# A two-model chain with an eight-expert layer: GpSimd takes four (in the last expert two) of an expert's 42 lower-part subtractions

## The chip, the cores and the metric

One Trainium2 chip, one NeuronCore. The metric is the device time of one execution in microseconds. Three runs of the kernel before gave 2406.98, 2408.78 and 2412.73 us.

## The reference, cut to what matters

256 tokens of width 1024 in float32 pass through a two-layer model whose second layer ends in a mixture of experts, and then through a second two-layer model. The change touches only the experts:

```python
def swiglu(h, w_gu, w_down):
    g, u = jnp.split(h @ w_gu, 2, axis=-1)
    return (jax.nn.silu(g) * u) @ w_down

def moe_ffn(h, router, w_gu, w_down):        # 8 experts, 2 per token
    logits = (h @ router).astype(jnp.float32)
    top_val, top_idx = lax.top_k(logits, TOP_K)
    ...
    for e in range(N_EXPERTS):
        out = out + gate[..., e:e + 1] * swiglu(h, w_gu[e], w_down[e])
```

An expert's `w_gu` is 1024 x 7168 and its `w_down` 3584 x 1024, all float32.

## The kernel before

**Products in three parts.** TensorE computes a float32 product from rounded operands (type fp32r). Each operand is split in a high part (ScalarE copies it into an fp32r tensor) and a lower part (VectorE subtracts the high part from the original). A product is then high by high, high by low and low by high.

**Pieces, slots and units.** The weights of an expert come as 21 pieces of 2048 KB, each by one DMA of SyncE's queue into one of three slots (`slots`, a ring; `NSLOT` is 3). A piece is cut into two units of 128 x 2048 elements, so an expert has 42 units, numbered l = 0 to 41 here; units 2k and 2k+1 are of one piece. Units 0 to 27 belong to the gate and up weights (`w_gu`), 28 to 41 to `w_down`. For each unit `Units.split_hi` (ScalarE, the tile `uh_moe_w`) waits for the landing and for TensorE to have used unit n - 3, because the buffers of the high and lower parts are three units deep. `Units.split_lo` (VectorE, the tile `ul_moe_w`) waits for the high part:

```python
    def split_lo(self, e, n):
        u, S = self.units[n], self.S
        s = self.place(u)
        e.wait_ge(*S.a.at((self.name, "hi", n)))
        e.tensor_tensor(self.view(self.lo, n), u.raw(s.t), self.view(self.hi, n).bitcast(F32), ALU.subtract).then_inc(*self.low_signal(n).up((self.name, "lo", n)))
        if u.last and not u.home:
            self.slots.leave(u.key, self.low_signal(n))
```

`u.last` holds for the second unit of a piece (odd l). Its lower part is what frees the slot, and SyncE issues the DMA of the piece three further on when that is done. `low_signal(n)` is GpSimd's signal for the units in `on_gpsimd`, and VectorE's otherwise.

**TensorE** takes the units in order (`use_tensor`): it waits once, ahead of a unit's first matmul, for its lower part, and issues 12 matmuls with 512 columns. After units 5, 9, 13, 17, 21, 25 and 28 it also transposes four blocks of the hidden rows (`hrow`, line 138), and while the next expert's tokens come in (`coming`, units 29 to 34) those of `Xrow`.

**The order of work** is written out by hand. `round_vector` issues, for each n, the lower part of unit n and then the work beside unit n - 2 (`AHEAD` is 2): `hidden_vector` (`ehTl`), the product `hrow`, the tokens of the next expert (`HT`, `XGl`), the sum `Y`. `round_scalar` does the same with the high parts. In the last expert VectorE also adds what the experts 0 to 6 made to X: `come_back_vector`, called four times, beside units 12, 14, 16 and 18, so ahead of the lower parts of 15, 17, 19 and 21. Each call waits for the landing of a gather.

**GpSimd's program** (`gpsimd` in `experts`) scatters the tokens to the experts' rows, then for each expert fetches the rows of the expert after next (`Xrow`) and writes the expert's result out (`moe_made<-HT`). After expert 6's result has landed it issues four gathers (line 188) into `Yrow`, of which two are tiles named `HT` in the trace. The fourth waits for the first `come_back_vector`.

**Names in rows.** Line 147 is the helper of every tensor_tensor, 141 of every activation, 134 of every matmul, 138 of transposes, 182 of DMAs, 155 of scalar_tensor_tensor. `XGh` and `XGl` are the high and lower parts of an expert's tokens, `ehTh` and `ehTl` those of the hidden values.

Of the kernel before, what the change touches and what calls it, by code (L numbers as in the profile page):

```python
# [23 lines left out]
NE = 8  # L24
# [2483 lines left out]
def experts(c):  # L2508
# [5 lines left out]
    M = c.moe = Stage(c, "moe")  # L2514
# [35 lines left out]
    def units_of(rest):  # L2550
        out = []
        for x in range(NE):
            for j in range(7):
                for p_ in range(2):
                    for k0 in (0, 4):
                        key = ("moe", x, j, p_)
                        out.append(Unit(key, (KC, 512), slice(k0, k0 + 4), slice(0, 512), k0 > 0, raw_place if key == RAW and not rest else None))
            out += down_units(("moe", x), 28)
        return out

    U = Units(M, "w", units_of(False), 2048, buffers=[c.put(at, f"u{n}_moe_w", [128, 3, 2048], R32) for n, at in (("h", 16.5), ("l", 74.5))])
    EARLY = 1
    slots_again = c.ring("slots_again", c.slot, "again_weights")
    U2 = Units(again, "w", units_of(True), 2048, None, slots_again, (U.hi, U.lo))
    NU, PER = len(U), 42
    dbanks, ubanks = c.pool(range(6, 8)), c.pool(range(6))

    def at(n):
# [49 lines left out]
    def gather_vector(e, S, blk, x, step):  # L2618
        if step == 0 and placed(S, x):
            e.wait_ge(*M.v.at("pos"))  # L2620
            if x:
                e.wait_ge(*S.t.at(("XG", x - 1, 4)))
            for hf in range(2):
                e.tensor_scalar(Pe[:, hf, :], K["iota"][:, blk * CAP:blk * CAP + 128], pos[:, hf, x:x + 1], ALU.is_equal, sel[:, hf, x:x + 1], ALU.mult).then_inc(*S.v.up(("Pe", x)))
        if step == 2 and (S is again or x == NE - 1):
            ps = c.psum.of((S.name, "PT", x))
            e.wait_ge(*S.t.at(("PT", x)))
            if x > 1 and S is again:
                e.wait_ge(*S.t.at(("put", x - 2)))
            e.tensor_copy(PT[x % 2][:, :, :].rearrange("p h t -> p (h t)"), ps.t[:, 0:256]).then_inc(*S.v.up(("PT", x)))  # L2630
            c.psum.leave((S.name, "PT", x), S.v)
        if step in (3, 4):
            k0 = 4 * (step - 3)
            ps = c.psum.of((S.name, "XG", x, k0))
            e.wait_ge(*S.t.at(("XG", x, k0)))
            if x:
                e.wait_ge(*S.v.at(("XGl", x - 1, 4)))
            else:
                e.wait_ge(*M.t.at("logits"))
            for k in range(k0, k0 + 4):  # L2640
                e.tensor_scalar(XGf[:, k, :], ps.t[:, (k - k0) * 128:(k - k0 + 1) * 128], s1[:, k:k + 1], ALU.mult, s2[:, k:k + 1], ALU.add).then_inc(*S.v.up(("XGf", x, k0)))
            c.psum.leave((S.name, "XG", x, k0), S.v)
        if step == 5:
            for k0 in (0, 4):
                low_rows_vector(e, S, x, k0)
# [142 lines left out]
    def use_vector(e, S, n):  # L2788
        x, l = at(n)
        if l == 4 and x and S is again:  # L2790
            low_sum_vector(e, S, x - 1)
        if l < 28:
            j = l // 4
            if l % 4 == 1 and j:
                hidden_vector(e, S, x, j - 1)
            if l % 4 == 3:
                ps = c.psum.of((S.name, "row", x, j, 1))
                e.wait_ge(*S.t.at(("row", x, j, 1)))
                e.wait_ge(*S.a.at(("silu", x, j)))
                e.tensor_tensor(hrow[j % 2][:, :], hrow[j % 2][:, :], ps.t[:, :], ALU.mult).then_inc(*S.v.up(("h", x, j)))  # L2800
                c.psum.leave((S.name, "row", x, j, 1), S.v)
            if l == 7 and x and S is again:
                put_vector(e, S, x - 1)
            if S is M and x == NE - 1 and l in COMING_BACK:
                come_back_vector(e, COMING_BACK.index(l))
            return
        if l == 28:
            hidden_vector(e, S, x, 6)
        if l == PER - 1 and (x < NE - 1 or S is again):
            summed_vector(e, S, x)  # L2810
# [25 lines left out]
    def coming(n):  # L2836

        x, l = at(n)
        return (x + 1, l - 29) if 29 <= l < 35 and x + 1 < NE else None
# [22 lines left out]

    def round_vector(e, S, W, blk, begun):
        for n in range(NU + AHEAD):
            if (EARLY + 1 if S is M else 0) <= n < NU:
                W.split_lo(e, n)
            if n == AHEAD - 1:
                begun(e)
            if n == AHEAD and S is M:
                shared_vector(e)  # L2870
            if n >= AHEAD:
                use_vector(e, S, n - AHEAD)
                if coming(n - AHEAD):
                    gather_vector(e, S, blk, *coming(n - AHEAD))
# [139 lines left out]
    def gpsimd(e):  # L3014
        before.wait_for(e, "end")
        e.memset(rw[:, :, :], 0.0).then_inc(*M.g.up("rw"))
        e.wait_ge(*M.g.at("rw"))
        e.dma_start(rw[:, :, 0:NE], io["moe_router"][0].rearrange("(k p) e -> p k e", p=128)).then_inc(*router_landed.up("router"))
        e.dma_start(place[:, :], c.cn["place"]).then_inc(*place_landed.up("place"))
        e.dma_start(fn[:, :], io["final_norm"].partition_broadcast(128)).then_inc(*norm_landed.up("norm"))  # L3020
        e.wait_ge(*c.zeroed.at("zeroed"))
        e.wait_ge(*M.v.at("to"))
        for i in range(4):
            e.scatter_rows(c.sent[:, :], to[:, i:i + 1], xn[:, i % 2, :]).then_inc(*sent_landed.up("sent"))
        e.wait_ge(*sent_landed.at("sent"))

        def fetch(x):
            if x > 1:
                e.wait_ge(*M.t.at(("XG", x - 1, 4)))
            e.dma_start(Xrow[:, :], c.sent[x * CAP:(x + 1) * CAP, :]).then_inc(*xrow_landed.up(("xrow", x)))  # L3030

        fetch(1)
        for x in range(NE - 1):
            if x + 2 < NE:
                fetch(x + 2)
            e.wait_ge(*M.v.at(("Y", x, 1)))
            e.dma_start(c.made[x * CAP:(x + 1) * CAP, :], Y).then_inc(*made_landed.up(("made", x)))
        e.wait_ge(*made_landed.at(("made", NE - 2)))
        e.wait_ge(*M.v.at("fro"))
        e.wait_ge(*M.v.at(("XGl", NE - 1, 4)))  # L3040
        e.wait_ge(*M.t.at(("XG", NE - 1, 4)))
        for i in range(4):
            if i > 2:
                e.wait_ge(*M.v.at(("back", i - 3)))
            e.gather_rows(Yrow[i % 3][:, :] if i % 3 else Yrow[0], c.made[:, :], fro[:, i:i + 1]).then_inc(*yrow_landed[i % 3].up(("yrow", i)))
        M.g.mark("end")
        again.g.mark("end")
# [56 lines left out]
    def vector(e):  # L3104
        norm_vector(c, e, M, 1)
        before.wait_for(e, "end")
        turned_half(e, M, M.v, True)
        round_vector(e, M, U, 0, routed_vector)
        begun = M.v.n

        def last_put():
            M.v.n = begun
            summed_vector(e, M, NE - 1)
            low_sum_vector(e, M, NE - 1)
            put_vector(e, M, NE - 1)
            M.v.mark("end")

        with second(e, [again.v], last_put):
            last_put()
            M.wait_for(e, "end")  # L3120
            round_vector(e, again, U2, 1, lambda e: [gather_vector(e, again, 1, 0, s) for s in range(6)])
            low_sum_vector(e, again, NE - 1)
            put_vector(e, again, NE - 1)
        again.v.mark("end")
        e.wait_ge(*norm_landed.at("norm"))
        for h in range(2):
            e.wait_ge(*again.a.at(("rst", h)))
            e.scalar_tensor_tensor(X[:, h, :], X[:, h, :], c.rst[:, h:h + 1], fn[:, :], ALU.mult, ALU.mult).then_inc(*again.v.up(("X", h)))
# [994 lines left out]
def program(nc, io, cn, out):  # L4123
    c = Kit(nc, io, cn, out)
    stages = [first(c), hybrid(c), dense(c), mamba(c), experts(c)] + [layer(c, l) for l in range(2)]
    x_out = c.event_signal("out_landed", 16)
    last = stages[-1].result
# [91 lines left out]
```

## Time and profile before

| | us |
|---|---|
| median of three runs | 2408.78 |
| lowest, highest | 2406.98, 2412.73 |
| the profiled execution's own time | 2405.78 |
| its span, first to last instruction | 2404.0 |
| TensorE (PE) busy | 2297.5 (96% of the span) |
| VectorE (DVE) busy | 1947.7 (81%) |
| ScalarE (ACT) busy | 1455.3 (61%) |
| GpSimd (POOL) busy | 251.6 (10%) |

The busy times are of one profiled execution. They are averages over many stages; the experts run from 663 us to 1626 us of the span, some 120 us each. PE and PEld are TensorE's matmuls and weight loads, SP is SyncE, whose rows are DMA issues.

### The profile page before, as it was taken

Reading aid. Unit: us, or ns where it says so; the run is one execution under the profiler, and the core shown is the slowest. Engines: PE = TensorE matmul, PEld = TensorE weight load, DVE = VectorE, ACT = ScalarE, POOL = GpSimd, SP = SyncE. Lnnn points to the kernel's source line nnn. Section 1 sums busy time; section 2 is a strip of 40 time slices with the busy share of each in tenths; the row PEclk is TensorE's granted clock in tenths of the full one; section 3 lists DMA queues with packets and bytes.
Section 4 is the critical chain, followed back from the end, with each engine's and each line's share of the span. In section 5 each row is a group of like instructions: output and inputs, shape, how many; then the busy total and the mean of one; then the engine's idle time right before and its main releaser. Section 6 shows DMA issues by size and latency. Waiting matters only on the chain.

```text
span 2404.0 us, 32442 instructions
## 1 busy us (share of the span) xinstructions
PE 2297.5 (96%) x13637; PEld 2011.0 (84%) x13637; DVE 1947.7 (81%) x2190; ACT 1455.3 (61%) x1665; POOL 251.6 (10%) x306
## 2 busy tenths in 40 slices
PE   5998999999999999999999999998999999999998
PEld 4876998888778888888888888787988998988997
DVE  6868878898689898999898999987667866867874
ACT  3344443677577777777777777765556555555562
POOL 1100111111010000000000000102401211421210
PEclk7998999999999999999999999999999999999999
DMA  9764888644589999999999999985323554315451
GB/s 335 235 208 149 289 298 315 252 155 158 185 327 365 384 366 390 369 391 367 386 367 385 372 385 356 404 311 194 106 88 141 210 210 158 106 71 171 180 210 70
DMA packets 146804, 626.31 MB, mean 261 GB/s; under 512 B 19128, under 2 KB 33818, under 8 KB 125146
## 3 DMA queue, kind: packets, MB, share of 16 engines
q1 hardware_dynamic: 125968, 554.39, 61.6%
q0 software_dynamic: 19600, 69.37, 8.0%
q8 instruction: 109, 1.79, 0.3%
q10 hardware_dynamic: 1082, 0.40, 0.1%
q14 instruction: 45, 0.37, 0.0%
HBM read 613.08 MB, written 11.04 MB: 260 GB/s over the span
## 4 chain that ended last, share of the span: by engine, by line
PE 73%; DVE 16%; ACT 4%; DMA 4%; issue 2%; POOL 0%; PEldq 0%; SPq 0%; PEld 0%; ACTq 0%; POOLq 0%; DVEq 0%
PE ps L134 71%; DVE ul_moe_w L147 4%; DMA slots<-in_moe_w_gu 2%; PE ps L138 2%; ACT uh_moe_w L141 1%; DVE eb L147 1%; DMA slots<-in_hyb_mod_w 1%; DVE HT L152 1%; DVE ul_ssm_w L147 1%; DVE gate L155 1%; DVE ul_in L147 1%; DVE xn L155 1%; ACT xn L141 0%; DVE xn L152 0%; DVE XGl L147 0%
## 5 line engine op out<-in xcount | busy, mean ns | idle before, releaser
L147 DVE TENSOR_TENSOR ul_moe_w<-slots,uh_moe_w 128x2048 fp32r<-128x2048 f32 x334 | 760.3, 2289 | 90.9 <-ACT uh_moe_w L141 90.1
L141 ACT ACTIVATE uh_moe_w<-slots 128x2048 fp32r<-128x2048 f32 x334 | 640.8, 1923 | 179.1 <-PE ps L134 128.0
L134 PE MATMUL ps<-uh_moe_w,XGh 128*128 128x512 f32 x896 | 354.8, 396 | 7.7 <-DVE ul_moe_w L147 6.5
L134 PE MATMUL ps<-uh_moe_w,XGl 128*128 128x512 f32 x896 | 349.4, 390 | 0.0
L134 PE MATMUL ps<-ul_moe_w,XGh 128*128 128x512 f32 x896 | 349.1, 390 | 0.0
L147 DVE TENSOR_TENSOR ul_ffn<-slots,uh_ffn 128x2048 fp32r<-128x2048 f32 x64 | 145.8, 2291 | 79.3 <-ACT uh_ffn L141 79.3
L134 PEld LDWEIGHTS ps<-uh_moe_w,XGh 128*128 128x128 f32 x896 | 168.3, 188 | 46.9 <-DVE ul_moe_w L147 13.1
L134 PE MATMUL ps<-HTf,uh_ffn 128*128 128x256 f32 x704 | 199.4, 283 | 2.0 <-DVE HTlf L147 2.0
L134 PE MATMUL ps<-HTf,ul_ffn 128*128 128x256 f32 x704 | 199.2, 283 | 0.0
L134 PE MATMUL ps<-HTlf,uh_ffn 128*128 128x256 f32 x704 | 199.2, 283 | 0.0
L134 PEld LDWEIGHTS ps<-uh_moe_w,XGl 128*128 128x128 f32 x896 | 168.2, 188 | 35.7
L134 PEld LDWEIGHTS ps<-ul_moe_w,XGh 128*128 128x128 f32 x896 | 168.4, 188 | 33.2
L134 PE MATMUL ps<-uh_moe_w,ehTh 128*128 128x512 f32 x448 | 177.4, 396 | 1.5 <-DVE ul_moe_w L147 1.5
L134 PE MATMUL ps<-ul_moe_w,ehTh 128*128 128x512 f32 x448 | 174.4, 389 | 0.0
L141 ACT ACTIVATE uh_ffn<-slots 128x2048 fp32r<-128x2048 f32 x66 | 125.8, 1915 | 72.3 <-PE ps L134 70.7
L134 PE MATMUL ps<-uh_moe_w,ehTl 128*128 128x512 f32 x448 | 138.2, 390 | 0.0
L134 PEld LDWEIGHTS ps<-HTf,uh_ffn 128*128 128x128 f32 x704 | 135.2, 192 | 2.4 <-DVE HTlf L147 2.4
L134 PEld LDWEIGHTS ps<-HTlf,uh_ffn 128*128 128x128 f32 x704 | 135.2, 192 | 0.0
L134 PEld LDWEIGHTS ps<-HTf,ul_ffn 128*128 128x128 f32 x704 | 135.2, 192 | 0.0
L134 PE MATMUL ps<-HTm,uh_in 128*128 128x256 f32 (+1 forms) x336 | 100.2, 298 | 6.5 <-DVE gcv L155 3.8
L141 ACT ACTIVATE uh_dense_w<-slots 128x2048 fp32r<-128x2048 f32 x33 | 63.0, 1917 | 66.3 <-PE ps L134 66.3
L134 PEld LDWEIGHTS ps<-uh_moe_w,ehTh 128*128 128x128 f32 x448 | 84.1, 188 | 21.2 <-DVE ul_moe_w L147 4.5
(557 smaller groups left out, 5366.4 us busy)
## 6 DMA issues: line engine op xcount, KB each, us to landing
slots<-in_moe_w_gu SPq DMA_DIRECT2D x111, 2048.0 KB, 9.7
slots<-in_moe_w_down SPq DMA_DIRECT2D x56, 2048.0 KB, 9.4
slots<-in_w_up SPq DMA_DIRECT2D x20, 2048.0 KB, 8.5
slots<-in_w_in SPq DMA_DIRECT2D x14, 2048.0 KB, 8.3
slots<-in_dense_w_gu SPq DMA_DIRECT2D x10, 2048.0 KB, 10.7
slots<-in_ssm_w_in SPq DMA_DIRECT2D x10, 2048.0 KB, 10.2
slots<-in_w_down SPq DMA_DIRECT2D x10, 2048.0 KB, 7.8
slots<-in_dense_w_down SPq DMA_DIRECT2D x5, 2048.0 KB, 11.4
```

Source lines behind the costliest of these rows:

```text
L134: return self.e.matmul(o, lhsT, rhs, start=start, stop=stop, skip_group_check=skip) if self.e else DONE
L138: return self.e.transpose(o, i, ident[0:n, 0:n]) if self.e else DONE
L141: return self.e.activation(o, i, f, **kw) if self.e else DONE
L147: return self.e.tensor_tensor(o, a, b, op) if self.e else DONE
L152: return self.e.tensor_scalar(o, a, s1, None, op0) if op1 is None else self.e.tensor_scalar(o, a, s1, s2, op0, op1)
L155: return self.e.scalar_tensor_tensor(o, a, s, b, op0, op1) if self.e else DONE
```

## The change

From expert 1 on the lower parts of the units 7, 13, 21 and 27 of an expert are computed by GpSimd; in the last expert (7) those of units 7 and 13 only. These are 26 units. All are second units of their piece. VectorE skips them. GpSimd's program waits for VectorE's lower part of the unit before, then for the high part, and subtracts. Expert 0 and the overflow round stay as they were.

```diff
+    SHARED = (7, 13, 21, 27)
+    U.on_gpsimd = tuple(x * 42 + l for x in range(1, NE) for l in SHARED[:2 if x == NE - 1 else 4])
...
     def round_vector(e, S, W, blk, begun):
         for n in range(NU + AHEAD):
-            if (EARLY + 1 if S is M else 0) <= n < NU:
+            if (EARLY + 1 if S is M else 0) <= n < NU and n not in W.on_gpsimd:
                 W.split_lo(e, n)
...
+        def shared_low(e, n):
+            e.wait_ge(*M.v.at(("w", "lo", n - 1)))
+            U.split_lo(e, n)
+
         fetch(1)
         for x in range(NE - 1):
+            if x:
+                for l in SHARED:
+                    shared_low(e, x * PER + l)
             if x + 2 < NE:
                 fetch(x + 2)
             e.wait_ge(*M.v.at(("Y", x, 1)))
             e.dma_start(c.made[x * CAP:(x + 1) * CAP, :], Y).then_inc(*made_landed.up(("made", x)))
+        for l in SHARED[:2]:
+            shared_low(e, (NE - 1) * PER + l)
         e.wait_ge(*made_landed.at(("made", NE - 2)))
         e.wait_ge(*M.v.at("fro"))
         e.wait_ge(*M.v.at(("XGl", NE - 1, 4)))
```

How it moves the instructions. On GpSimd, at the end of the experts, the program before has (`Xrow` and `moe_made` are the fetches and the results, the line 188 rows the four gathers):

```order
L182 DMA Xrow<-moe_sent 128x1024
L182 DMA moe_made<-HT 128x1024 x2
L188 DMA HT<-moe_made,efro 128x1024
L188 DMA Yrow<-moe_made,efro 128x1024 x2
L188 DMA HT<-moe_made,efro 128x1024
L179 MEMSET uh_in 128x512
```

and now, at the same place:

```order
L182 DMA Xrow<-moe_sent 128x1024
L182 DMA moe_made<-HT 128x1024
L147 TENSOR_TENSOR ul_moe_w<-slots,uh_moe_w 128x2048 x4
L182 DMA moe_made<-HT 128x1024
L147 TENSOR_TENSOR ul_moe_w<-slots,uh_moe_w 128x2048 x2
L188 DMA HT<-moe_made,efro 128x1024
L188 DMA Yrow<-moe_made,efro 128x1024 x2
L188 DMA HT<-moe_made,efro 128x1024
```

Expert 6's four subtractions stand ahead of its result, and the last expert's two, of units 7 and 13, stand between that result and the gathers.

On VectorE, the beginning of such an expert before, from the sum `Y` (`HT<-ps,gate`) of the expert before it on:

```order
L147 TENSOR_TENSOR HT<-ps,gate 128x512 x2
L147 TENSOR_TENSOR ul_moe_w<-slots,uh_moe_w 128x2048 x4
L147 TENSOR_TENSOR hrow<-hrow,ps 128x512
L147 TENSOR_TENSOR ul_moe_w<-slots,uh_moe_w 128x2048 x2
L147 TENSOR_TENSOR ehTl<-ps,ehTh 128x512
L147 TENSOR_TENSOR ul_moe_w<-slots,uh_moe_w 128x2048 x2
L147 TENSOR_TENSOR hrow<-hrow,ps 128x512
```

and now:

```order
L147 TENSOR_TENSOR HT<-ps,gate 128x512 x2
L147 TENSOR_TENSOR ul_moe_w<-slots,uh_moe_w 128x2048 x4
L147 TENSOR_TENSOR hrow<-hrow,ps 128x512
L147 TENSOR_TENSOR ul_moe_w<-slots,uh_moe_w 128x2048
L147 TENSOR_TENSOR ehTl<-ps,ehTh 128x512
L147 TENSOR_TENSOR ul_moe_w<-slots,uh_moe_w 128x2048 x2
L147 TENSOR_TENSOR hrow<-hrow,ps 128x512
```

Unit 7's subtraction has left the pair of units 6 and 7; what stood behind it, `ehTl`, now follows unit 6. Nothing else moves on VectorE, and TensorE's and ScalarE's orders are the same.

## Rows read from the trace of the kernel before

**Rows 1.** The page: its first line and TensorE's row of part 1.
```profile
span 2404.0 us, 32442 instructions
...
PE 2297.5 (96%) x13637; PEld 2011.0 (84%) x13637; DVE 1947.7 (81%) x2190; ACT 1455.3 (61%) x1665; POOL 251.6 (10%) x306
```

**Rows 2.** Stretches of experts 0, 3 and 7; columns: us, busy times, PEclk, DMA share, GB/s.
```profile
663.00:786.40 123.40, 119.90 (x541) 98.00 (x542) 110.20 (x93) 90.23 (x60) 8.29 (x6) 1.00 0.91 349
...
1025.70:1145.50 119.80, 118.97 (x541) 97.91 (x539) 107.76 (x69) 88.31 (x58) 1.07 (x2) 1.00 0.97 379
...
1505.00:1625.80 120.80, 119.57 (x533) 96.62 (x531) 106.29 (x62) 83.71 (x54) 9.98 (x5) 1.00 0.88 349
```

**Rows 3.** TensorE's waits in 786:1626: total us, times, longest.
```profile
PE ps L134 <- DVE ul_moe_w L147: 4.9, 12, 1.0
```

**Rows 4.** Timeline 1800:1816, all engines: start us, us, instruction, idle before.
```profile
1804.66 1.91 ACT L141 ACTIVATE uh_ffn<-slots 128x2048 fp32r<-128x2048 f32 x1
1804.79 1.23 DVE L147 TENSOR_TENSOR ul_out<-slots,uh_out 128x1024 fp32r<-128x1024 f32 x1 [1.55 <-ACT uh_out L141]
...
1806.65 4.62 POOL L147 TENSOR_TENSOR ul_ffn<-slots,uh_ffn 128x2048 fp32r<-128x2048 f32 x1 [10.49 <-ACT uh_ffn L141]
1806.99 1.42 DVE L147 TENSOR_TENSOR mixTl<-ps,mixTh 128x256 fp32r<-128x256 f32 x4 [0.97 <-ACT mixTh L141]
...
1808.76 4.72 DVE L147 TENSOR_TENSOR ul_out<-slots,uh_out 128x1024 fp32r<-128x1024 f32 x2 [0.36 <-ACT uh_out L141]
```

**Rows 5.** Timeline of expert 3: units 12 to 14, first matmuls of 13 and 14.
```profile
1056.47 4.56 DVE L147 TENSOR_TENSOR ul_moe_w<-slots,uh_moe_w 128x2048 fp32r<-128x2048 f32 x2
...
1061.55 2.29 DVE L147 TENSOR_TENSOR ul_moe_w<-slots,uh_moe_w 128x2048 fp32r<-128x2048 f32 x1
...
1062.02 0.39 PE L134 MATMUL ps<-uh_moe_w,XGh 128*128 128x512 f32 x1
...
1065.10 0.48 PE L134 MATMUL ps<-uh_moe_w,XGh 128*128 128x512 f32 x1
```

**Rows 6.** Expert 3, unit 27: VectorE's lower part and TensorE's first matmul.
```profile
1098.24 2.29 DVE L147 TENSOR_TENSOR ul_moe_w<-slots,uh_moe_w 128x2048 fp32r<-128x2048 f32 x1 [0.32 <-ACT uh_moe_w L141]
...
1101.99 0.39 PE L134 MATMUL ps<-uh_moe_w,XGh 128*128 128x512 f32 x1
```

**Rows 7.** Lower parts of units 6 and 7, first matmul of 7: experts 2, 3.
```profile
921.01 4.50 DVE L147 TENSOR_TENSOR ul_moe_w<-slots,uh_moe_w 128x2048 fp32r<-128x2048 f32 x2 [0.84 <-ACT uh_moe_w L141]
...
926.20 0.39 PE L134 MATMUL ps<-uh_moe_w,XGh 128*128 128x512 f32 x1
...
1039.72 4.50 DVE L147 TENSOR_TENSOR ul_moe_w<-slots,uh_moe_w 128x2048 fp32r<-128x2048 f32 x2 [0.80 <-ACT uh_moe_w L141]
...
1045.23 0.39 PE L134 MATMUL ps<-uh_moe_w,XGh 128*128 128x512 f32 x1
```

**Rows 8.** Last expert, VectorE: units 6 and 7; units 12 and 13; the first come_back_vector.
```profile
1519.05 4.49 DVE L147 TENSOR_TENSOR ul_moe_w<-slots,uh_moe_w 128x2048 fp32r<-128x2048 f32 x2 [0.89 <-ACT uh_moe_w L141]
...
1536.46 4.49 DVE L147 TENSOR_TENSOR ul_moe_w<-slots,uh_moe_w 128x2048 fp32r<-128x2048 f32 x2 [1.40 <-ACT uh_moe_w L141]
...
1544.84 1.28 DVE L155 SCALAR_TENSOR_TENSOR X<-HT,eshare,X 128x1024 f32<-128x1024 f32 x1
```

**Rows 9.** GpSimd's timeline: the first gather.
```profile
1520.36 1.86 POOL L188 DMA_INDIRECT HT<-moe_made,efro x1 [11.64 <-DMA moe_made<-HT]
```

**Rows 10.** DMA issues in 1519:1522.4: the first gather; last number: us to landing.
```profile
HT<-moe_made,efro POOLq DMA_INDIRECT x1, 11.4
```

**Rows 11.** A piece's DMA in 1061:1062 and in 1560:1562; last number: us to landing.
```profile
slots<-in_moe_w_gu SPq DMA_DIRECT2D x1, 2048.0 KB, 9.8
...
slots<-in_moe_w_gu SPq DMA_DIRECT2D x1, 2048.0 KB, 7.6
```

**Rows 12.** The stretches behind the experts, columns as in rows 2.
```profile
1626.00:1636.00 10.00, 2.55 (x8) 1.34 (x8) 7.55 (x10) 5.70 (x11) 0.00 (x0) 0.84 1.03 382
1636.00:1650.00 14.00, 13.37 (x98) 12.67 (x99) 7.55 (x11) 7.71 (x14) 6.41 (x16) 0.87 0.73 254
```

## The prediction

> **What bounds the kernel now.** I read the page first: TensorE is busy for 96% of the span [rows 1], so time can be won only where it waits. The change touches the experts alone, so I cut the trace into experts. Expert 3 has TensorE busy for 118.97 of 119.80 us and the last for 119.57 of 120.80, at the full granted clock, while VectorE is busy for 107.76 and 106.29 and the weight DMAs hold 97% and 88% of the DMA engines [rows 2]. TensorE's own waits say what relief can be worth: over experts 1 to 7 it waited for VectorE's lower parts 12 times, 4.9 us in total [rows 3]. Nothing in this stage can give back more than about 5 us. VectorE is loaded, but it is not the bound.
>
> What remains is how much room a lower part has. A high part starts when TensorE leaves the unit three back, a lower part follows it, and TensorE wants it two units later. In rows: the lower parts of units 12 and 13 of expert 3 end at 1056.47 + 4.56 = 1061.03 and TensorE starts unit 13 at 1062.02, so **0.99 us** of room [rows 5]. The trace has the same room (0.98 or 0.99) at unit 13 and at unit 21 of experts 1 to 6. Unit 27, with transposes ahead of it, has 1101.99 - 1100.53 = **1.46 us** [rows 6]. Unit 7 has 926.20 - 925.51 = 0.69 us in expert 2 and 1045.23 - 1044.22 = 1.01 in expert 3, the mean **0.85**, which is also about the mean over experts 1 to 6 [rows 7].
>
> **The change, part by part.** *Taken from VectorE:* 26 subtractions of 2.29 us [rows 6], 59.5 us of its busy time. VectorE mostly had idle time there, and the four shared units of an expert are not where TensorE waited, so this is worth nothing; the ends are 0 and the 4.9 us of rows 3, and I take 0.
>
> *Given to GpSimd:* the same form, 128x2048 from a slot and a high part, took 4.62 us on GpSimd, which started 1806.65 - 1806.57 = 0.08 us after ScalarE's end [rows 4]. That is 2.33 us more than VectorE's 2.29, and VectorE also starts a subtraction up to 0.08 us before its last one ends. TensorE starts 0.06 us or so after the lower part it waited for. Lateness per unit, for TensorE, on the times of rows 5 to 7:
> - unit 13: VectorE ends unit 12 at 1058.76; GpSimd 1058.84 to 1063.46; TensorE at 1063.52 instead of 1062.02: **1.50 us**. Unit 21 the same.
> - unit 27: the high part is ready 0.04 before 1098.24; GpSimd 1098.28 to 1102.90; TensorE 1102.96 instead of 1101.99: **0.97 us**.
> - unit 7: VectorE ends unit 6 at 923.30 (expert 2) and 1042.02 (expert 3); GpSimd ends 4.70 later, TensorE is late by 1.86 and 1.55: mean **1.70 us**.
>
> TensorE has no idle time in which it could make this up: the high part of unit n + 3 waits for its end of unit n, so everything moves along. Per expert 1.70 + 1.50 + 1.50 + 0.97 = 5.67 us, for experts 1 to 6 **34.0 us**.
>
> *What the later end delays besides.* (a) VectorE's next lower part. Rows 4 show a VectorE subtraction with two SBUF inputs issued at 1808.76, while GpSimd's ran: alone it takes 1.23 us, and here the pair took 4.72, which puts the first one's end near 1812.35, 1.1 us after GpSimd's end. It stood still until GpSimd was done, while four with a PSUM input in the same stretch kept 0.35 us each. The Trainium skill, page "SBUF — State Buffer", section "Who interferes with whom", states it so: the second of the two to issue blocks fully. Here unit 14's lower part starts at GpSimd's end, 1063.46 instead of 1061.55, 1.9 us later, with TensorE's start of it 1.5 us later; unit 14 had 1.26 us of room (TensorE at 1065.10, lower part done at 1063.84 [rows 5]), so 0.8 is left: 0 us, as long as GpSimd does start first. It does, since the wait for unit 12's lower part is made for this and VectorE's next operand is ready only 2.7 us after. (b) The slot. It comes free 2.4 us later and TensorE wants the piece 1.5 us later. A piece took 9.8 us to land behind the one before it and 7.6 where the queue was shorter [rows 11]: the later issue mostly shortens the queueing. Ends: 0, and 0.9 us at each of the 20 units 7, 13 and 21, 18 us. I take 0, because 2.2 us of queueing are there to absorb 0.9. (c) GpSimd's own queue. `Xrow` and `moe_made` of experts 1 to 6 wait for later events than unit 27's and unit 2's, and don't move.
>
> *The last expert.* Here the queue does matter. The gathers now stand behind units 7 and 13. Unit 7: VectorE ends unit 6 at 1521.34, so GpSimd ends at 1526.04 and TensorE is 1.6 us late. VectorE had idled 1.40 us ahead of unit 12 [rows 8], waiting for its high part, which takes in most of that; I let it end unit 12 some 0.4 us after the 1538.75 of before, and GpSimd is done with unit 13 at 1539.2 + 4.70 = 1543.9. Then the first gather issues, at 1544.2 instead of 1520.36 [rows 9], and lands 11.4 us later [rows 10], at 1555.6. VectorE's first `come_back_vector` ran at 1544.84 [rows 8] and now runs at 1555.7, **10.9 us** later. Queued behind it on VectorE are the lower parts of units 15 and on; unit 15's had only 0.06 us of room, so TensorE is 10.9 us late there, the latenesses of units 7 and 13 included. The other gathers are issued a few microseconds behind the first or wait for the first `come_back_vector`, and their users move along by 10.9; I take nothing for them. Bounds: the weight queue runs dry during the stall, and the gather may land sooner in the proportion of rows 11, after 11.4 x 7.6 / 9.8 = 8.8 us (8.3 for the expert); or unit 13 ends later by its room, 1 to 2 us (12.7).
>
> *The clock.* TensorE would idle for some 9 us ahead of unit 15. Where it was busy for 2.55 of 10 us the granted clock averaged 0.84, and still 0.87 in the next 14 us [rows 12], so it fell from 2.4 to 1.2 GHz for about 3.2 and 3.6 us. Behind the stall that is 1.8 us of lost work at most, while VectorE is again the slower one through unit 22, so between 0 and 1.8 us: I take 0.5.
>
> **Sum:** 34.0 + 10.9 + 0.5 = 45.4 us on the profiled execution's 2405.8, so 2451.2. The median of the runs shown lies 3.0 above that execution: **about 2454 us**, 1.9% slower.
>
> How solid is the 4.62? The Trainium skill, page "Perfetto Trace Analysis", section "GPSIMD Engine Instruction", says that a GpSimd span in a profile is unreliable. Rows 4 check it from outside: the blocked VectorE subtraction ended where GpSimd's recorded end plus its own time puts it, to 0.15 us. If the true end were 0.15 us earlier each time, the sum would be 4 us less.
>
> **The rivals.** A difference below 0.2% (5 us) is what a measurement of this kernel can't tell from no change.
> 1. *The late slots come through.* The DMA engines are held for 97% in expert 3 [rows 2], which speaks for it; the 7.6 us landing speaks against. 18 us more: 2472. Chance 0.13.
> 2. *The gathers don't stall VectorE*, because they land at once in an emptied queue, or TensorE catches up: only about 3.2 of the 10.9 us are left, 2446. Chance 0.12.
> 3. *The clock falls at the small waits too.* The Trainium skill, page "TensorE: Matmul & The Clock Gate", section "A second HAM failure mode: psum-queue depth-cycling", tells of short idles between groups of matmuls that make the clock swing. In expert 0 TensorE lacked 3.5 of 123.4 us and the clock stayed 1.00 [rows 2]. Price by rows 12: up to 1.8 us at each of 26 waits, 47 us, so 2501. Chance 0.03.
> 4. *Faster.* The deciding point is GpSimd's time against 2.29 plus the room. If its part were done within about 3.2 us, TensorE would not wait at units 13, 21 and 27, VectorE's relief would remove part of the 4.9 us of rows 3, and with gathers that still land in time the kernel comes to about 2405. Rows 4, with 4.62 us, speak against it. Chance 0.02.
> 5. *The stage is DMA-bound and takes the lateness in.* Then the weights would come at the same pace as before and the change would cost only what TensorE's idle time can't hold. That idle time is 0.83 us in expert 3 [rows 2], so this has little to stand on; 2412. Chance 0.02.
>
> **How the numbers follow.** The forecast has 0.68; its own range, from the bounds of the last expert, the clock and the handovers, is 2444 to 2460. The range that holds 8 in 10 also reaches towards rival 1, where part of the 18 us may come: 2440 to 2470. Faster by over 0.2%: 0.02; within 0.2%: 0.02 (of rival 5); slower: 0.96.
>
> **What would show it.** In the changed profile: GpSimd has 26 more subtractions of about 4.6 us; TensorE's waits show some 26 for `ul_moe_w` of GpSimd with about 1.5 us each, 1.0 at unit 27; experts 1 to 6 take about 125 us each; GpSimd's first gather issues just after unit 13's subtraction, and VectorE waits for it for some 9 us ahead of the first `come_back_vector`; VectorE's busy time is lower by some 60 us less what it stands blocked. The prediction is wrong if GpSimd's subtractions take under 3.5 or over 5.5 us, if ScalarE's waits for weight DMAs grow from before, or if the last expert takes as long as the others.

## The result, and the profile after

The changed kernel takes **2455.26 us**, median of 4 runs (2451.58 to 2464.06); the kernel before 2410.37, median of 4. The ratio is 1.0194, with an interval of 1.0171 to 1.0217: about 45 us, or 1.9%, slower. The profiled execution of the change is the longest of its four, 2464.06 us; a second profiled one, of the first experiment, took 2454.57. First, from the page: the span and the busy times.

```profile
span 2462.3 us, 32468 instructions
...
PE 2316.0 (94%) x13637; PEld 2015.4 (82%) x13637; DVE 1927.8 (78%) x2164; ACT 1455.0 (59%) x1665; POOL 370.5 (15%) x332
```

VectorE lost 26 subtractions of 2.29 us, 59.5 us of work, and its busy time fell by 19.9 only [rows 1]. Of the other 40 us some 36 are in 26 subtractions of its own, one behind each of GpSimd's, which took 2.87 to 4.09 us instead of 2.29: there it stood blocked inside its own instructions. The group of GpSimd's lower parts (busy us, mean ns of one | idle before):

```profile
L147 POOL TENSOR_TENSOR ul_moe_w<-slots,uh_moe_w 128x2048 fp32r<-128x2048 f32 x26 | 119.7, 4603 | 389.6 <-DVE ul_moe_w L147 293.2 <-ACT uh_moe_w L141 96.4
```

Expert 3, the last expert, and 10 us inside the last (columns as in [rows 2]):

```profile
1046.50:1172.70 126.20, 120.54 (x540) 97.84 (x541) 105.92 (x65) 88.60 (x58) 19.53 (x6) 1.00 0.93 358
1554.40:1687.10 132.70, 123.59 (x532) 99.85 (x532) 105.43 (x60) 83.61 (x54) 17.34 (x7) 0.96 0.82 312
...
1610.00:1620.00 10.00, 10.00 (x40) 8.05 (x40) 9.21 (x7) 4.49 (x4) 0.00 (x0) 0.83 0.99 415
```

Expert 3 takes 6.4 us more than before, with TensorE busy for 5.66 us less than the stretch instead of 0.83 [rows 2]; its clock stays full. The last takes 11.9 more, and there the clock was lower. The waits in the experts 1 to 7 (total us, times, longest) say for whom:

```profile
ACT uh_moe_w L141 <- DMA slots<-in_moe_w_gu: 40.9, 29, 3.8
...
PE ps L134 <- POOL ul_moe_w L147: 33.0, 26, 1.7
...
PE ps L134 <- DVE ul_moe_w L147: 11.4, 12, 6.5
```

TensorE waits 26 times for GpSimd, once for each shared unit. Its waits for VectorE come to 4.9 us again beside the new 6.5 us one, as in [rows 3]. The timeline of expert 3 around its unit 13 shows one of the 26:

```profile
1080.01 2.29 DVE L147 TENSOR_TENSOR ul_moe_w<-slots,uh_moe_w 128x2048 fp32r<-128x2048 f32 x1 [0.75 <-ACT uh_moe_w L141]
...
1082.39 4.61 POOL L147 TENSOR_TENSOR ul_moe_w<-slots,uh_moe_w 128x2048 fp32r<-128x2048 f32 x1 [13.81 <-DVE ul_moe_w L147]
...
1083.04 0.69 DVE L147 TENSOR_TENSOR hrow<-hrow,ps 128x512 f32<-128x512 f32 x1 [0.74 <-PE ps L134]
...
1085.06 4.09 DVE L147 TENSOR_TENSOR ul_moe_w<-slots,uh_moe_w 128x2048 fp32r<-128x2048 f32 x1 [1.33 <-ACT uh_moe_w L141]
...
1087.06 0.50 PE L134 MATMUL ps<-uh_moe_w,XGh 128*128 128x512 f32 x1 [1.33 <-POOL ul_moe_w L147]
1087.40 0.40 PE L134 MATMUL ps<-ul_moe_w,XGh 128*128 128x512 f32 x1
```

Read it as a chain. VectorE's lower part of unit 12 ends at 1082.30, GpSimd starts 0.09 us later and ends at 1087.00, and TensorE starts unit 13 0.06 after that. VectorE's lower part of unit 14 issued at 1085.06 and lasted 4.09 us instead of 2.29: it ended at 1089.15, 2.15 after GpSimd's end, so it stood until GpSimd was nearly done. VectorE's `hrow`, which has one of its inputs in PSUM, ran inside GpSimd's time in its usual 0.69 us.

The last expert, from the timelines of GpSimd, VectorE and TensorE:

```profile
1590.45 4.61 POOL L147 TENSOR_TENSOR ul_moe_w<-slots,uh_moe_w 128x2048 fp32r<-128x2048 f32 x1 [13.83 <-DVE ul_moe_w L147]
1595.21 2.88 POOL L188 DMA_INDIRECT HT<-moe_made,efro  x1 [0.16 <-issue]
...
1593.12 4.09 DVE L147 TENSOR_TENSOR ul_moe_w<-slots,uh_moe_w 128x2048 fp32r<-128x2048 f32 x1 [1.33 <-ACT uh_moe_w L141]
1604.26 1.28 DVE L155 SCALAR_TENSOR_TENSOR X<-HT,eshare,X 128x1024 f32<-128x1024 f32 x1 [7.06 <-DMA HT<-moe_made,efro]
1605.46 2.28 DVE L147 TENSOR_TENSOR ul_moe_w<-slots,uh_moe_w 128x2048 fp32r<-128x2048 f32 x1
...
1607.80 0.79 PE L134 MATMUL ps<-uh_moe_w,XGh 128*128 128x512 f32 x1 [6.49 <-DVE ul_moe_w L147]
1608.39 0.63 PE L134 MATMUL ps<-ul_moe_w,XGh 128*128 128x512 f32 x1
```

The first gather issues behind unit 13's subtraction, VectorE stands 7.06 us in front of its first `come_back_vector`, unit 15's lower part is queued behind that, and TensorE waits 6.49 us. Its matmuls then take 0.63 us instead of 0.39, until 1613.1: the clock had fallen to 1.2 GHz, which is the 0.83 in the stretch above. The gather's landing, from the DMA issues of 1594:1596 (last number: us to landing):

```profile
HT<-moe_made,efro POOLq DMA_INDIRECT x1, 9.0
```

The clock fell once more in this profile, at the beginning of the last expert, behind a wait for the expert's first piece (TensorE's timeline, and the stretch behind the wait, columns as in [rows 2]):

```profile
1554.37 0.50 PE L134 MATMUL ps<-uh_moe_w,XGh 128*128 128x512 f32 x1 [1.94 <-DVE ul_moe_w L147]
...
1554.40:1560.00 5.60, 5.60 (x18) 4.44 (x19) 5.51 (x4) 2.90 (x2) 0.58 (x1) 0.70 0.77 269
```

The granted clock averaged 0.70 in these 5.6 us, 1.2 GHz for some 3.4 us of them, and the last expert's first unit took 1.7 us longer. In e_after, where TensorE does not wait at that place, the clock stayed full until the stall.

### The profile page after: what moved, and what is told of

Its sections match the earlier page's. It is cut to its first block, busy times and chain, and to the rows that moved or that the text cites. A ratio compares the mean times of both kernels' runs of the same rounds, so it can differ in the third digit from the quotient of the medians.

```text
span 2462.3 us, 32468 instructions
## 1 busy us (share of the span) xinstructions
PE 2316.0 (94%) x13637; PEld 2015.4 (82%) x13637; DVE 1927.8 (78%) x2164; ACT 1455.0 (59%) x1665; POOL 370.5 (15%) x332
## 4 chain that ended last, share of the span: by engine, by line
PE 60%; DVE 18%; DMA 8%; ACT 7%; POOL 5%; issue 2%; SPq 0%; POOLq 0%; ACTq 0%; DVEq 0%
PE ps L134 58%; DVE ul_moe_w L147 6%; DMA slots<-in_moe_w_gu 5%; POOL ul_moe_w L147 5%; ACT uh_moe_w L141 4%; PE ps L138 2%; DMA slots<-in_moe_w_down 1%; DVE eb L147 1%; DVE HT L152 1%; DMA slots<-in_hyb_mod_w 1%; DVE ul_ssm_w L147 1%; ACT xn L141 1%; DVE gate L155 1%; DVE xn L152 1%; DVE xn L155 0%
## 5 line engine op out<-in xcount | busy, mean ns | idle before, releaser
L147 DVE TENSOR_TENSOR ul_moe_w<-slots,uh_moe_w 128x2048 fp32r<-128x2048 f32 x308 | 736.2, 2407 | 126.9 <-ACT uh_moe_w L141 126.5
L147 POOL TENSOR_TENSOR ul_moe_w<-slots,uh_moe_w 128x2048 fp32r<-128x2048 f32 x26 | 119.7, 4603 | 389.6 <-DVE ul_moe_w L147 293.2
```

Of the source, the lines that this page charges most:

```text
L147: return self.e.tensor_tensor(o, a, b, op) if self.e else DONE
```

## The experiments

Each kernel's stage is read from its one profiled execution, between TensorE's first matmuls of the experts, as the difference to before: 718.6 us for experts 1 to 6 and 120.8 for the last [rows 2, and 786.4 for the start of expert 1]. Each group of runs has its own runs of the kernel before: 2408.02 us for the first four rows, 2410.74 for the next four, 2408.44 for the last two.

| kernel | median us | ratio (interval) | experts 1 to 6 | last expert |
|---|---|---|---|---|
| e_after | 2456.47 | 1.0200 (1.0180 to 1.0220) | +40.1 | +9.2 |
| e_gathers_first | 2454.85 | 1.0183 (1.0160 to 1.0205) | +40.7 | +2.6 |
| e_not_last | 2448.43 | 1.0160 (1.0138 to 1.0182) | +39.3 | +1.9 |
| e_last_only | 2417.93 | 1.0044 (1.0028 to 1.0059) | +0.3 | +8.4 |
| e_twice | 2446.18 | 1.0148 (1.0134 to 1.0162) | +37.1 | +3.9 |
| e_twice_free | 2450.84 | 1.0157 (1.0138 to 1.0175) | +40.5 | +3.3 |
| e_half | 2431.08 | 1.0085 (1.0066 to 1.0104) | +17.7 | 0.0 |
| e_half37 | 2449.13 | 1.0159 (1.0142 to 1.0176) | +32.7 | +1.5 |
| e_quarter | 2415.11 | 1.0023 (1.0007 to 1.0039) | +7.0 | +1.1 |
| e_only33 | 2416.40 | 1.0043 (1.0028 to 1.0059) | +10.0 | +2.2 |

In e_not_last, e_half37, e_quarter and e_only33 nothing is edited in the last expert, and it is still 1.1 to 2.2 us longer: differences of up to some 2 us between two profiles are not to be read as an effect of an edit.

**e_after: the change once more**, without an edit.

> The change again, as the mark for the other three. The sum of the prediction gives 45 us over the kernel before. Its first profile showed the experts 52.8 us longer and the rest of the program 5.4 us longer, the latter without any edit there, so the medians should come out 42 to 50 us apart.

The same result, 48.4 us over before. In its profiled execution the stage is 49.3 us longer; TensorE's lateness at each shared unit, as the mean of the six experts, is the same as in the first profile within 0.1 us.

**e_gathers_first: the gathers ahead of unit 13's lower part.**

```diff
-        for l in SHARED[:2]:
-            shared_low(e, (NE - 1) * PER + l)
+        shared_low(e, (NE - 1) * PER + SHARED[0])
...
             if i > 2:
+                shared_low(e, (NE - 1) * PER + SHARED[1])
                 e.wait_ge(*M.v.at(("back", i - 3)))
```

> All 26 units stay with GpSimd, but in the last expert the first three gathers are issued between unit 7 and unit 13, and the fourth behind unit 13. Theory (the stall of the last expert is GpSimd's queue order): the wait of VectorE ahead of the first come_back_vector is gone, TensorE keeps only the lateness of units 7 and 13 (some 3 us), and the time is 7 to 9 us below the change's, 36 to 38 over the kernel before. Rival (the gathers land late because the weight DMAs hold the queues, whatever the order): under 2 us below the change.

Its timelines of GpSimd and VectorE:

```profile
1576.53 2.87 POOL L188 DMA_INDIRECT HT<-moe_made,efro  x1 [0.17 <-issue]
...
1590.18 4.61 POOL L147 TENSOR_TENSOR ul_moe_w<-slots,uh_moe_w 128x2048 fp32r<-128x2048 f32 x1 [5.57 <-DVE ul_moe_w L147]
...
1596.86 1.27 DVE L155 SCALAR_TENSOR_TENSOR X<-HT,eshare,X 128x1024 f32<-128x1024 f32 x1
```

`come_back_vector` no longer waits, and the last expert costs 2.6 us instead of 9.2: the queue of GpSimd is the whole cause of the stall. The median moved by 1.6 us only, where 7 to 9 were expected and under 2 was the rival's figure. The number alone would have favoured the rival; its mechanism is refuted by the rows, since the gathers land in time. In the two profiled executions the 6.6 us won in the last expert stand against 7.8 us lost where the two programs are the same: the experts begin at 671.9 us here and at 664.1 in e_after. The last section shows where that comes from. That the medians hide the gain in the same way is likely and not shown, as the other executions have no trace.

**e_not_last and e_last_only: the two halves of the change.** `U.on_gpsimd` and the calls of `shared_low` for experts 1 to 6 alone, and for the last alone:

```diff
-    U.on_gpsimd = tuple(x * 42 + l for x in range(1, NE) for l in SHARED[:2 if x == NE - 1 else 4])
+    U.on_gpsimd = tuple(x * 42 + l for x in range(1, NE - 1) for l in SHARED)
```
```diff
-    U.on_gpsimd = tuple(x * 42 + l for x in range(1, NE) for l in SHARED[:2 if x == NE - 1 else 4])
+    U.on_gpsimd = tuple(x * 42 + l for x in (NE - 1,) for l in SHARED[:2])
```

> Only experts 1 to 6 share (24 units). Theory: per expert 1.9 + 1.6 + 1.6 + 1.2 = 6.3 us as the changed profile shows it, so 38 us over the kernel before, and the last expert again takes 121 us. Rival (the late slots hurt besides): up to 18 us more than that, with ScalarE's waits for weight DMAs grown by as much.

> Only the last expert shares (units 7 and 13). Theory: the two latenesses and the stall behind the gathers alone, 10 to 12 us over the kernel before. Together with the kernel in which only experts 1 to 6 share this should add up to the whole change; rival (they interact): the two sums miss the whole by over 5 us.

40.4 and 9.9 us over before (38 and 10 to 12 were expected), 50.3 together against 48.4 for the whole. The costs add up; neither part hides the other.

**e_twice: the lateness without GpSimd.** The kernel before, in which VectorE makes each of the 26 lower parts twice, the second after the first has ended:

```diff
+                if S is M and n in TWICE:
+                    u = W.units[n]
+                    e.wait_ge(*S.a.at((W.name, "hi", n)))
+                    e.tensor_tensor(W.view(W.lo, n), u.raw(W.place(u).t), W.view(W.hi, n).bitcast(F32), ALU.subtract).then_inc(*S.v.up())
+                    e.wait_ge(*S.v.now())
                 W.split_lo(e, n)
```

> GpSimd does none of it. VectorE makes the lower parts of the 26 units itself, each twice over, the second after the first has ended, so that the lower part is there about 4.7 us after the high part, as it is from GpSimd. The first pass of each pair is work the reference doesn't need. Theory (what costs is how late the lower part is, not which engine makes it): TensorE waits 1.3 to 1.7 us at each of the 26 units; experts 1 to 6 cost 34 to 40 us; the last expert has no stall behind the gathers, 3 to 4 us; in all 38 to 44 over the kernel before. Rival (GpSimd's use of SBUF or its hold on VectorE costs by itself): clearly less than the change without its last expert's stall, so under 30 us.

Its waits in the stage:

```profile
ACT uh_moe_w L141 <- DMA slots<-in_moe_w_gu: 50.3, 43, 3.0
PE ps L134 <- DVE ul_moe_w L147: 35.0, 36, 1.5
```

35.4 us over before, a little under the 38 to 44 expected. A lower part that is late by about as much, on VectorE itself, costs the stage almost the same: 37.1 against 40.1 us, with TensorE late by 1.66 at unit 7, 1.39 at 13 and 21 and 0.92 at 27. These are each some 0.1 us less than with GpSimd, which makes about 2.3 of the 3.0 us between the two. What costs is when the part is done; for GpSimd's doing the work, or its holding VectorE off, no more than 0.7 us of the stage is left, which two profiles do not resolve.

**e_twice_free: as late, but the slot free on time.** The second pass goes over the lower part in its own buffer (a maximum with itself), so the slot is released by the first:

```diff
                 W.split_lo(e, n)
+                if S is M and n in TWICE:
+                    o = W.view(W.lo, n)
+                    e.wait_ge(*S.v.at((W.name, "lo", n)))
+                    e.tensor_tensor(o, o.bitcast(F32), o.bitcast(F32), ALU.max).then_inc(*S.v.up((W.name, "lo", n)))
```

> As the kernel with the pass done twice, but the second pass reads and writes the lower part alone, so the slot comes free after the first and the next piece's DMA is issued on time; TensorE still waits for the second. Theory (the later slot is absorbed in the DMA queue): the same time as the kernel with two passes over the slot, within 3 us. Rival (the late slots come through): up to 18 us faster than that kernel.

```profile
ACT uh_moe_w L141 <- DMA slots<-in_moe_w_gu: 43.2, 31, 3.5
...
PE ps L134 <- DVE ul_moe_w L147: 37.2, 42, 1.6
```

ScalarE waits 15 us less for pieces (51.0 against 66.2, with those of `w_down`), and the kernel isn't faster: 2450.84 against 2446.18 us, 1.0157 against 1.0148, the intervals overlap. The medians lie 4.7 us apart where within 3 was expected, but on the other side from the rival's. As long as TensorE is late itself, a slot that comes free late costs nothing that shows here, and the first rival falls.

**e_half: VectorE makes the first half of each shared lower part, GpSimd the second**, experts 1 to 6; TensorE waits for both, and the slot is free when both are done:

```diff
+        if n in self.halved:
+            self.half_lo(e, n, slice(0, u.a // 2), S.v)
+            return
...
         def shared_low(e, n):
-            e.wait_ge(*M.v.at(("w", "lo", n - 1)))
-            U.split_lo(e, n)
+            u = U.units[n]
+            e.wait_ge(*M.a.at(("w", "hi", n)))
+            U.half_lo(e, n, slice(u.a // 2, u.a), M.g)
```

> Units 7, 13, 21 and 27 of experts 1 to 6 only. VectorE makes the first half of the lower part (128x1024), GpSimd the second half at the same time; TensorE waits for both, and GpSimd frees the slot. Theory (whichever of two instructions with two SBUF inputs starts first holds the other off): VectorE's half 1.2 us, GpSimd's stands still behind it and is recorded with about 3.4 us, the lower part is there 3.6 us after the high part instead of 2.3: TensorE is late by 0.3 to 0.6 us a unit where it had 0.99, about 0.1 or 0 at unit 27, 6 to 12 us in all. Rival (the two run side by side): GpSimd's half takes 2.3 to 2.4 us, TensorE doesn't wait, and the time is that of the kernel before within 3 us.

Its timeline at unit 21 of expert 1 (the x2 are unit 20's lower part and the half of 21), and its waits:

```profile
850.10 3.50 DVE L147 TENSOR_TENSOR ul_moe_w<-slots,uh_moe_w 128x2048 fp32r<-128x2048 f32 x2
...
852.42 3.45 POOL L147 TENSOR_TENSOR ul_moe_w<-slots,uh_moe_w 128x1024 fp32r<-128x1024 f32 x1 [19.70 <-DVE ul_moe_w L147]
```
```profile
ACT uh_moe_w L141 <- DMA slots<-in_moe_w_gu: 63.9, 48, 3.5
ACT uh_moe_w L141 <- DMA slots<-in_moe_w_down: 24.4, 19, 2.5
```

20.3 us over before, where 6 to 12 were expected. The halves do not run side by side: GpSimd's is held off until VectorE's is done, and at units 13 and 21 takes 3.45 us instead of the 2.40 that it takes in e_half37 where nothing holds it. TensorE is late by 0.37 us at units 13 and 21 and by 0.05 to 0.5 at unit 7. With the restarts that explains some 10 of the 17.7 us in the stage. The rest goes with ScalarE's waits for pieces, 88.3 us in total against 50.4 before. Part of that growth stands just where a late slot would put it: the pieces of units 18, 26 and 32 take the slots that units 13, 21 and 27 leave, and in experts 1 to 6 ScalarE waited for them for 14.9 us, against 2.8 before. So with the unit hardly late any more, the late slot shows. How much of the remaining 7 us is due to it is not shown, since no run has the halves with the slot free on time.

**e_quarter: three quarters and one quarter.**

```diff
-            self.half_lo(e, n, slice(0, u.a // 2), S.v)
+            self.half_lo(e, n, slice(0, 3), S.v)
...
-            U.half_lo(e, n, slice(u.a // 2, u.a), M.g)
+            U.half_lo(e, n, slice(3, 4), M.g)
```

> As the kernel with halves in experts 1 to 6, but VectorE makes three quarters of the lower part (128x1536) and GpSimd the last quarter (128x512). Theory (the parts run one after the other, and TensorE waits only for what comes later than 2.29 us plus its room): 1.8 us for VectorE, then about 1.2 more for GpSimd, 3.0 us after the high part, where 3.28 are allowed at units 13 and 21: no wait of TensorE there or under 0.1 us, under 5 us over the kernel before in experts 1 to 7. Rival (a hand-over costs by itself, whatever the size): 0.3 us or more a unit, as with the halves, 10 to 20 us.

```profile
829.28 2.87 POOL L147 TENSOR_TENSOR ul_moe_w<-slots,uh_moe_w 128x512 fp32r<-128x512 f32 x1 [15.45 <-DVE ul_moe_w L147]
```
```profile
ACT uh_moe_w L141 <- DMA slots<-in_moe_w_gu: 60.9, 50, 2.9
ACT uh_moe_w L141 <- DMA slots<-in_moe_w_down: 20.2, 18, 2.4
```

6.7 us over before, a little more than the 5 that were the most expected. Practically no wait of TensorE at the shared units is left, and a quarter, still held off by VectorE, takes 2.87 us. What remains are the waits for pieces, 81.1 us, of which 15.5 at units 18, 26 and 32.

**e_half37: the halves at units 35 and 37**, of experts 0 to 6, on the kernel before; the edit is that of e_half with

```diff
+    SHARED = (35, 37)
+    U.halved = tuple(x * 42 + l for x in range(NE - 1) for l in SHARED)
```

> Units 35 and 37 of experts 0 to 6 are halved in the same way. These are the units at which VectorE is late before (room 0.06 us at unit 37, because it also scales the next expert's tokens). Theory by the hold: unit 37's part comes no earlier, since GpSimd's half can only follow VectorE's, so no change or up to 5 us slower. Rival (side by side): unit 37 is ready 1 us sooner, its slot too, and the DMA waits at the next expert's begin shrink, 1 to 5 us faster.

Its timelines of GpSimd, VectorE and TensorE in expert 4:

```profile
1266.55 2.40 POOL L147 TENSOR_TENSOR ul_moe_w<-slots,uh_moe_w 128x1024 fp32r<-128x1024 f32 x1 [0.77 <-ACT uh_moe_w L141]
1273.87 6.39 POOL L147 TENSOR_TENSOR ul_moe_w<-slots,uh_moe_w 128x1024 fp32r<-128x1024 f32 x1 [4.92 <-ACT uh_moe_w L141]
...
1271.24 2.27 DVE L147 TENSOR_TENSOR ul_moe_w<-slots,uh_moe_w 128x2048 fp32r<-128x2048 f32 x1
1273.44 1.28 DVE L147 TENSOR_TENSOR XGl<-HT,XGh 128x512 fp32r<-128x512 f32 x2
1274.64 3.42 DVE L147 TENSOR_TENSOR ul_moe_w<-slots,uh_moe_w 128x1024 fp32r<-128x1024 f32 x2
...
1280.40 0.77 PE L134 MATMUL ps<-uh_moe_w,ehTh 128*128 128x512 f32 x1 [3.78 <-POOLq L191]
1280.96 0.63 PE L134 MATMUL ps<-ul_moe_w,ehTh 128*128 128x512 f32 x1
```

38.4 us over before, where 0 to 5 were expected, the widest miss of the study. Unit 35's half starts first and takes 2.40 us. Unit 37's issues at 1273.87, while VectorE goes through two `XGl` and two lower parts back to back until 1278.06, and it ends at 1280.26, 2.2 us after the last of them: it stood through the whole run, and TensorE with it for 3.78 us. An instruction that has issued on GpSimd is of no use while VectorE's with two inputs in SBUF follow each other without a gap. The clock adds to this. Behind each of six waits of 3.8 us, in experts 0, 1 and 3 to 6, it fell to 1.2 GHz, matmuls took 0.63 us as in the last row, and unit 37's twelve took 2.4 us longer (1.6 in expert 3), 13.5 us in all. Behind the seventh wait, of 1.61 us in expert 2, it stayed full. Expert 0, which shares here too, took 7.0 us more, and this stands outside the table's two columns.

**e_only33: a whole lower part where there is more room**, unit 33 of experts 1 to 6 alone, from the change:

```diff
-    SHARED = (7, 13, 21, 27)
-    U.on_gpsimd = tuple(x * 42 + l for x in range(1, NE) for l in SHARED[:2 if x == NE - 1 else 4])
+    SHARED = (33,)
+    U.on_gpsimd = tuple(x * 42 + l for x in range(1, NE - 1) for l in SHARED)
```

> GpSimd makes the whole lower part of one unit of each of experts 1 to 6, unit 33, where the trace of before has the most room (1.82 us). Theory: lateness = 4.7 - 2.3 - room, so 0.6 to 0.75 us a unit against 1.6 at units 13 and 21 with their 0.99 of room; some 4 to 5 us over the kernel before. Rival (VectorE, which is behind at units 35 to 37, is held off by GpSimd's subtraction and passes that on): over 1.5 us an expert, 9 us or more.

Its timeline in expert 1:

```profile
876.53 4.61 POOL L147 TENSOR_TENSOR ul_moe_w<-slots,uh_moe_w 128x2048 fp32r<-128x2048 f32 x1 [86.30 <-ACT uh_moe_w L141]
...
879.20 4.10 DVE L147 TENSOR_TENSOR ul_moe_w<-slots,uh_moe_w 128x2048 fp32r<-128x2048 f32 x1 [3.15 <-ACT uh_moe_w L141]
...
881.19 0.50 PE L134 MATMUL ps<-uh_moe_w,ehTh 128*128 128x512 f32 x1 [0.42 <-POOL ul_moe_w L147]
```

8.0 us over before, between the 4 to 5 of the theory and the 9 of the rival. Unit 33 itself is late by 0.66 us, as the sum of its room foresaw, but the experts grow by 1.7 us each: VectorE's next lower part is held off (4.10 us), VectorE has work close behind it there, and units 36 and 37 start 1.07 us later still. Here the rival was right beside the theory: the hold is passed on.

## The prediction, step by step

The kernel was to take 2454 us, and takes 2455.26. Three of the terms were off, not all in the same direction, so part of that agreement is luck.

- **The relief is worth nothing.** Right: TensorE's waits for VectorE outside the new stall came to 4.9 us again (11.4 less 6.5).
- **GpSimd takes 4.62 us.** Right: 4.603 us, 26 times, started about 0.1 us after what it waited for.
- **Lateness per unit, 1.70, 1.50, 1.50 and 0.97 us.** Right at the unit itself: TensorE's start to start gives 1.8, 1.49, 1.49 and 1.02. **Mis-sized was the sum per expert**, 5.67 us. The unit behind each late one is longer by 0.13 to 0.17 us more, since the first matmuls after a wait take 0.50 and 0.40 us instead of 0.39, which makes 6.4. That is 38.2 us in six experts (37.7 in e_after), and 2.3 to 2.7 more went to waits for pieces, mostly at the start of experts: 40.1 in e_after and 40.9 in the first profile, where the sum had 34.0.
- **VectorE stands blocked until GpSimd is done, at no cost.** Right for all four units: the one behind grows by no more than the restart. e_twice has no hold and costs within 3.0 us of the change's 40.1. The Trainium skill, page "SBUF — State Buffer", section "Who interferes with whom", has the two engines exclude each other; the 4.09 us here, the 3.45 us of the half and the 2.87 us of the quarter agree. In e_half37 GpSimd was kept out for longer than one instruction of VectorE takes. e_only33 shows the place where the hold does cost, 1.07 us an expert.
- **The late slot costs 0.** Right here, and the reason given (queueing absorbs it) is incomplete. e_twice_free shows that freeing the slot on time brings nothing while TensorE is late; e_half and e_quarter show that with TensorE nearly on time the waits for pieces rise from 50.4 to 88.3 and 81.1 us. This speaks for TensorE's own lateness as the cover. The prediction had named growing waits of ScalarE for pieces as a sign of being wrong, and they did grow a little: from 50.4 to 54.5 us in the first profile and 55.9 in e_after. At units 18, 26 and 32, where the late slots would show, they did not grow (2.8 us before, 2.0 and 0), so the sign was too coarse.
- **The last expert, 10.9 us, and the clock, 0.5.** The mechanism was right, and e_gathers_first took it away alone. **Mis-sized was the gather's landing**, 11.4 us: it took 9.0, near the lower bound of 8.8. TensorE's terms in the last expert are 1.2 us at unit 7, 1.3 at unit 13, 6.1 at the stall and 2.4 in the unit behind it, whose matmuls ran at 1.2 GHz; 0.4 us were made up around unit 13 and 1.3 behind the stall: some 9.4 in all. e_after has 9.2, the first profile 11.9, with 1.7 of matmuls at 1.2 GHz at its beginning and 0.7 near its end. Predicted were 11.4. **Mis-sized was the clock too**: its loss was bounded by 1.8 us, with 3.6 us at 1.2 GHz, and the unit behind the stall lost 2.4 us, as the clock stayed low for all its 5.3 us. Less the 1.3 made up, the term of 0.5 comes to 1.1 (0.6 in e_after, which lost 1.9).
- **The whole.** The stage was to cost 45.4 us and cost 49.3 in e_after and 52.8 in the first profile. That the median still fell on the forecast has to do with the stretches outside the experts, which cost 8.4 us more ahead of them and 3.0 less behind in the first profile, and 1.1 more and 1.6 less in e_after. The median agrees better than the terms do, and that is luck.
- **The rivals.** Late slots: refuted by e_twice_free. Gathers without a stall: refuted by the change's own 7.06 us. The clock at small waits: refuted for the shared units, it stayed full through the 26 waits there, in expert 3 with four of 0.86 to 1.66 us. The mechanism itself exists: the clock fell behind a wait of 1.94 us at the last expert's beginning in the first profile, which cost 1.7 us, and in e_half37 behind each wait of 3.8 us. Faster, and a stage that takes the lateness in: refuted by e_not_last.

On GpSimd's recorded times: the Trainium skill, page "Perfetto Trace Analysis", section "GPSIMD Engine Instruction", calls such spans unreliable. For this instruction the trace bears the recorded spans out: TensorE started about 0.05 us after the recorded end in each of the 26 cases.

Every version that gave GpSimd a part was slower than the kernel before; the least costly is e_quarter, 1.0023.

## What to carry to other kernels

Before work moves to a slower engine, write down for each piece how long after its earliest end the bound engine wants it, and compare that room with the difference of the two durations: here 0.85 to 1.46 us against 2.33, and most of the cost of the whole change follows from it, whatever the busy time says. Look also at what stands behind the moved work in its new queue (the gather) and what the moved work holds off (VectorE's next lower part), and ask what room those have. When a subtraction with both inputs in SBUF is split between VectorE and GpSimd, count the two parts one after the other, not side by side. Price a wait of several microseconds with the clock that it costs besides: 2.4 us behind 3.8 here.

## What was not expected of the hardware

**The clock ahead of the experts differs from execution to execution.** The stretch of 183 to 207 us, identical in all these programs, has in order: the kernel before, the change, e_after, e_gathers_first (columns as in [rows 2]).

```profile
183.00:207.00 24.00, 19.35 (x108) 16.10 (x108) 17.97 (x44) 7.78 (x18) 1.58 (x3) 0.73 0.23 67
```
```profile
183.00:207.00 24.00, 19.33 (x92) 16.01 (x91) 13.41 (x36) 7.49 (x19) 1.59 (x3) 0.51 0.21 66
```
```profile
183.00:207.00 24.00, 19.35 (x108) 16.12 (x108) 18.03 (x42) 7.92 (x18) 1.59 (x3) 0.73 0.22 67
```
```profile
183.00:207.00 24.00, 19.34 (x95) 16.21 (x95) 13.71 (x36) 7.81 (x21) 1.58 (x3) 0.51 0.23 66
```

TensorE ran at 1.2 GHz for 13.7 us in two of them and for 23.9 in the others, which moves what follows by some 5 us. The stretch of 650 to 672 us has the rest (the kernel before, then the change):

```profile
650.00:672.00 22.00, 18.66 (x138) 15.46 (x138) 17.04 (x58) 11.13 (x14) 0.36 (x1) 1.00 0.38 137
```
```profile
650.00:672.00 22.00, 17.70 (x131) 16.44 (x130) 13.98 (x38) 8.05 (x19) 2.20 (x3) 0.77 0.51 181
```

The granted clock averaged 1.00 there before and 0.77 in the change; e_after has 0.92 and e_gathers_first 0.77. The experts begin at 663 to 664 us in the kernel before and e_after, and at 671.5 to 671.9 in the change and e_gathers_first. Two medians of this kernel can so differ by some microseconds with the same stage; a cost below 8 us is read from the stage, not from the time. What decides which of the two happens stays open.

**GpSimd is held off for longer than one instruction of VectorE.** 6.39 us instead of 2.40 in e_half37, through a run of four.

**The length of a wait alone does not say whether the clock falls.** Behind the six waits of 3.8 us in e_half37 it fell each time, and behind one of 1.94 us in the change's last expert. It stayed full through waits of 1.5 to 1.8 us at the shared units, and through one of 2.40 us in expert 0 of the kernel before (TensorE's timeline, and the 10 us behind it):

```profile
674.53 0.50 PE L134 MATMUL ps<-uh_moe_w,XGh 128*128 128x512 f32 x1 [2.40 <-DVE ul_moe_w L147]
...
674.40:684.40 10.00, 9.87 (x45) 8.20 (x46) 9.51 (x6) 5.42 (x4) 4.70 (x3) 1.00 0.91 333
```

**A wait costs a little more than its length**, mostly 0.13 to 0.17 us at each of the waits of 0.9 to 1.7 us here, beyond the wait.
